# Query projection ahead of the attention, instead of between its steps

## The edit

All eight query units run in a row before the first pair, and nothing of them is left between the steps of the attention. The table keeps seven blocks of the output projection, in pairs 6 and 7. Keys and gate sums of a pair count on one semaphore and its values on another; keys of pair t+2 load once the scores of pair t have been read, values of pair t+1 once the products of pair t-1 are done. `qT` holds all pairs; four instead of six attention outputs have buffers of their own, the others go to `xh` and `xl`. Units 2 to 7 of the output projection and the first two of the next feed-forward use four PSUM places instead of two.

```diff
-FILL = ((2, 2, 2, 2),) * 5 + ((2, 1, 1, 1), (1, 1, 1, 0), (2, 2, 2, 1))
-APART = 6
+FILL = ((0, 0, 0, 0),) * (PAIRS - 2) + ((0, 2, 2, 1), (0, 0, 1, 1))
+APART = 4
-PAIR_LOADS = 8
+KEY_LOADS, VALUE_LOADS = 5, 3
...
-            def pair(t, b):
-                got = pair_in[b]
+            def keys(t):
+                b, got = t % 2, keys_in[t % 2]
...
+            def values(t):
+                b, got = t % 2, values_in[t % 2]
                 sp.dma_start(vp[:, b, 0:4, :], prompt_values[t]).then_inc(got, 16)
...
             for t in range(PAIRS):
-                if t < 4:
-                    load(first["q"] + 4 + t, t, q_w[4 + t], KD)
-                else:
-                    load(first["fox_out"] + t - 4, t - 4, out_w[t - 4], KD)
+                if 0 < t < PAIRS - 1:
+
+                    sp.wait_ge(av_done, 2 * t)
+                    values(t + 1)
                 if t + 2 < PAIRS:
 
-                    sp.wait_ge(av_done, 2 * (t + 1))
-                    pair(t + 2, t % 2)
+                    sp.wait_ge(qk_done, 7 * t + 7)
+                    sp.wait_ge(max_ready, 9 * t + 9)
+                    keys(t + 2)
...
-            ahead(first["q"] + 2)
+            for n in range(2, PAIRS + 2):
+                ahead(first["q"] + n)
             cached_keys(0)
             cached_keys(1)
             for t in range(PAIRS):
...
-                if t < PAIRS - 1:
-                    ahead(first["q"] + t + 3)
...
-            take_q(0, pair_psum(0))
-            take_q(1, pair_psum(2))
+            for n in range(PAIRS):
+                if n:
+                    split_lo(dve, u + n + 2, None, (n + 2) % 4, KD)
+                take_q(n, unit_psum(n))
             for t in range(PAIRS):
...
-                if t < PAIRS - 1:
-                    split_lo(dve, u + t + 3, None, (t + 3) % 4, KD)
-                if t < 5:
-                    take_q(t + 2, pair_psum(0))
...
             unit(QU + 1, 1, KD, xh, xl, spread_rstd)
+            for n in range(2, PAIRS):
+                unit(QU + n, n % 4, KD, xh, xl)
...
-            fill(0, 0)
             pe.wait_ge(kTc_ready, 2)
             for t in range(PAIRS):
-                pe.wait_ge(taken, QU + max(t + 1, 2))
+                if t == 0:
+                    pe.wait_ge(taken, QU + PAIRS)
                 scores(t)
...
-                unit(FU + n, n % 4, KD, fox_hi, fox_lo)
-            ffn("ffn2_1")
+                unit(FU + n, n % 4, KD, fox_hi, fox_lo, ring=DEEP)
+            ffn("ffn2_1", after_two=False)
```

More of the change, by code:

```diff
@@ L243, in encoder @@
         ftok = sb("kv", "ftok", [P, TT, FOX_HEADS])
-        qT = sb("fox", "qT", [P, 4, T])
+        qT = sb("fox", "qT", [P, PAIRS, T])
         kTp = sb("fox", "kTp", [P, 2, T])
@@ L371, in encoder @@
         cum_stored = sem("cum_stored")
-        pair_in = [sem(f"pair_in{i}") for i in range(2)]
+        keys_in = [sem(f"keys_in{i}") for i in range(2)]
+        values_in = [sem(f"values_in{i}") for i in range(2)]
         ck_in = sem("ck_in")
@@ L511, in pair @@
                 sp.dma_start(vp[:, b, 5, :], old_values[t]).then_inc(got, 16)
+            keys(0)
             sp.dma_start(ckp[:, :, :], A["cache_k"][0].rearrange("n (t e) d -> n t (e d)", e=2)).then_inc(ck_in, 16)
-            pair(0, 0)
-            pair(1, 1)
+            keys(1)
+            values(0)
+            values(1)
+            for n in range(4):
+                load(first["q"] + 4 + n, n, q_w[4 + n], KD)
             out_w = tiles_of(A["fox_w_out"][0])
+            for n in range(4):
+                load(first["fox_out"] + n, n, out_w[n], KD)
             for t in range(PAIRS):
-                if t < 4:
-                    load(first["q"] + 4 + t, t, q_w[4 + t], KD)
-                else:
-                    load(first["fox_out"] + t - 4, t - 4, out_w[t - 4], KD)
+                if 0 < t < PAIRS - 1:
+                    sp.wait_ge(av_done, 2 * t)
+                    values(t + 1)
                 if t + 2 < PAIRS:
-                    sp.wait_ge(av_done, 2 * (t + 1))
-                    pair(t + 2, t % 2)
+                    sp.wait_ge(qk_done, 7 * t + 7)
+                    sp.wait_ge(max_ready, 9 * t + 9)
+                    keys(t + 2)
             for s in range(4):
@@ L1163, in take_q @@
                 dve.wait_ge(unit_done, first["q"] + n + 1)
-                nc.vector.scalar_tensor_tensor(qT[:, n % 4, :], place, (D // FOX_HEADS) ** -0.5,
+                nc.vector.scalar_tensor_tensor(qT[:, n, :], place, (D // FOX_HEADS) ** -0.5,
                                                rstd[:, :], ALU.mult, ALU.mult).then_inc(taken, 1)
@@ L1172, in max_heads @@
             def max_heads(t):
-                dve.wait_ge(pair_in[t % 2], 16 * PAIR_LOADS * (t // 2 + 1))
+                dve.wait_ge(keys_in[t % 2], 16 * KEY_LOADS * (t // 2 + 1))
                 for e, i in MAX_ORDER:
@@ L1228, in _ @@
                 normalise_sample(t)
-                if t == 6:
-                    take_q(7, pair_psum(0))
                 copy_second(t, 1)
-                if t < PAIRS - 1:
-                    split_lo(dve, u + t + 3, None, (t + 3) % 4, KD)
-                if t < 5:
-                    take_q(t + 2, pair_psum(0))
             prompt_lo(PAIRS - 1)
@@ L1240, in take_fox @@
                 n = 4 * i + s
-                take_h(first["fox_out"] + n, s, n, 1.0, G_FFN2 + KD if n < APART else None)
+                take_h(first["fox_out"] + n, s, n, 1.0, G_FFN2 + KD if n < APART else None, DEEP)
             section(dve, "fox_out", split_lo, take_fox)
@@ L1505, in last_out, with ffn @@
                 turn(KD - 1)
-            def ffn(name, norm=True):
+            def ffn(name, norm=True, after_two=True):
                 for part, (j0, n) in enumerate(FF_PARTS):
-                    units(f"{name}_in{part}", xh, xl, x_arrives() if part == 0 else None, norm and part == 0, DEEP, part == 0)
+                    units(f"{name}_in{part}", xh, xl, x_arrives() if part == 0 else None, norm and part == 0, DEEP, after_two and part == 0)
                     n0 = n_act[0]
@@ L1735, in blocks_of @@
                     mm.then_inc(unit_done, 1)
-            n_fill = [2 * KD]
+            n_fill = [PAIRS * KD]
             def fill(t, slot):
@@ L1746, in fill @@
                         pe.wait_ge(taken, QU + n)
[L1747 to L1751, removed]
+                    pe.wait_ge(fox_ready, 2 * k + 2)
+                    blocks_of(QU + n, 0, fox_hi, fox_lo, k, k + 1)
             def scores(t):
                 b = t % 2
-                pe.wait_ge(pair_in[b], 16 * PAIR_LOADS * (t // 2 + 1))
+                pe.wait_ge(keys_in[b], 16 * KEY_LOADS * (t // 2 + 1))
                 if t:
@@ L1765, in scores @@
                         bank, c0 = S_PLACE[e][i]
-                        nc.tensor.matmul(ps[:, bank, c0:c0 + KEYS[i]], qT[r, t % 4, P * i:P * i + P], kTp[r, b, 0:KEYS[i]],
+                        nc.tensor.matmul(ps[:, bank, c0:c0 + KEYS[i]], qT[r, t, P * i:P * i + P], kTp[r, b, 0:KEYS[i]],
                                          start=True, stop=False)
@@ L1778, in scores_sample @@
                 for r in rows:
-                    nc.tensor.matmul(ps[r, 7, 0:PAST], qT[r, t % 4, TP:T], kTc[r, t, :], start=True, stop=True)
+                    nc.tensor.matmul(ps[r, 7, 0:PAST], qT[r, t, TP:T], kTc[r, t, :], start=True, stop=True)
                 for r in rows:
-                    nc.tensor.matmul(ps[r, 7, PAST:PAST + TS], qT[r, t % 4, TP:T], kTp[r, b, TP:T], start=True, stop=False)
+                    nc.tensor.matmul(ps[r, 7, PAST:PAST + TS], qT[r, t, TP:T], kTp[r, b, TP:T], start=True, stop=False)
                 for r in rows:
@@ L1806, in values @@
             def values(t):
+                pe.wait_ge(values_in[t % 2], 16 * VALUE_LOADS * (t // 2 + 1))
                 if t + 1 < PAIRS:
```

## The program it belongs to

```python
def fox_mixer(h, w_q, w_out, k, v, cumf, kpos, qpos, c_q):
    q = (h @ w_q).reshape(B, L, FOX_HEADS, FOX_DH)       # 1024 -> 16 heads x 64
    ...
    o = lax.map(lambda a: fox_block(a[0], a[1], a[2], k, v, cumf, kpos), blocks)
    return o.reshape(B, L, FOX_W) @ w_out

def fox_block(q_blk, c_blk, qpos, k, v, cumf, kpos):
    s = jnp.einsum('bqhd,bkhd->bhqk', q_blk, k) * (FOX_DH ** -0.5)
    s = s + c_blk[..., None] - cumf[:, :, None, :]       # forget gates (transposes left out)
    s = jnp.where(qpos[:, None] >= kpos[None, :], s, -jnp.inf)
    return jnp.einsum('bhqk,bkhd->bqhd', jax.nn.softmax(s, axis=-1), v)
```

## Where the time went without the edit

| | before |
|---|---|
| median of the timed runs | 2633.97 us |
| profiled execution, its own time | 2630.49 us |
| span of the profile | 2628.3 us |
| TensorE (PE) matmul busy | 2555.7 us, 97% |
| VectorE (DVE) busy | 1044.4 us, 40% |
| ScalarE (ACT) busy | 677.3 us, 26% |
| the chain that ended last | PE 93%, DVE 4%, ACT 2% |

### One profiled run, no edit

One profiled execution on the slowest core, in us unless ns is written; L12 is line 12 of the kernel. 1 busy time (PEld: TensorE's weight loads), 2 busy tenths in 40 slices (PEclk: granted clock), 3 DMA queues, 4 the chain that ended last, 5 costly groups with the idle time before them and its releaser, 6 DMA issues.

```text
span 2628.3 us, 43815 instructions
## 1 busy us (share of the span) xinstructions
PE 2555.7 (97%) x18716; PEld 2452.9 (93%) x18716; DVE 1044.4 (40%) x1516; ACT 677.3 (26%) x943; POOL 361.4 (14%) x284
## 2 busy tenths in 40 slices
PE   8999999999999999999999989999999889999998
PEld 7999999979797978999999989999998779999998
DVE  4332334544445445332334333323335644332333
ACT  3221222121212222221222232212223532221222
POOL 3100113110111103100113221100121012100112
PEclk9999999999999999999999999999999999999999
DMA  4232233222222213232232432322323332232331
GB/s 138 80 100 65 84 92 89 78 71 66 73 71 79 68 52 93 80 105 64 81 93 77 137 102 80 92 85 73 88 81 90 105 90 73 87 101 61 88 94 47
DMA packets 392437, 221.70 MB, mean 84 GB/s; under 512 B 7968, under 2 KB 383616, under 8 KB 392304
## 3 DMA queue, kind: packets, MB, share of 16 engines
q1 hardware_dynamic: 387472, 205.13, 27.0%
q0 software_dynamic: 4640, 14.58, 1.7%
q10 hardware_dynamic: 192, 0.04, 0.0%
HBM read 206.01 MB, written 13.71 MB: 84 GB/s over the span
## 4 chain that ended last, share of the span: by engine, by line
PE 93%; DVE 4%; ACT 2%; issue 1%; DMA 0%; SPq 0%; ACTq 0%; POOL 0%; DVEq 0%; POOLq 0%
PE ps L1414 85%; PE ps L1586 1%; DVE wl L546 1%; PE ps L1642 1%; PE ps L1766 1%; PE ps L1578 1%; DVE xl L827 1%; PE ps L1817 1%; ACT wh L541 1%; PE ps L1794 1%; DVE h L858 0%; PE ps L1596 0%; PE ps L1676 0%; ACT xh L582 0%; PE ps L1635 0%
## 5 line engine op out<-in xcount | busy, mean ns | idle before, releaser
L546 DVE TENSOR_TENSOR wl<-raw,wh 128x1024 fp32r<-128x1024 f32 (+3 forms) x352 | 452.9, 1287 | 1324.6 <-ACT wh L541 1324.6
L1414 PE MATMUL ps<-xh,wl 128*128 128x288 f32 x4000 | 863.3, 298 | 6.2 <-DVE xl L827 4.6
L1414 PE MATMUL ps<-xh,wh 128*128 128x288 f32 x4000 | 853.9, 295 | 0.0
L1414 PE MATMUL ps<-xl,wh 128*128 128x288 f32 x4000 | 853.8, 295 | 0.0
L541 ACT CAST wh<-raw 128x1024 fp32r<-128x1024 f32 (+3 forms) x352 | 375.8, 1068 | 1201.3 <-PE ps L1414 1201.3
L1414 PEld LDWEIGHTS ps<-xh,wl 128*128 128x128 f32 x4000 | 643.3, 189 | 15.0 <-issue 8.1
L1414 PEld LDWEIGHTS ps<-xl,wh 128*128 128x128 f32 x4000 | 644.0, 189 | 0.0
L1414 PEld LDWEIGHTS ps<-xh,wh 128*128 128x128 f32 x4000 | 643.8, 189 | 0.0
L1310 POOL TENSOR_TENSOR rsilu<-silu,rstd 128x576 f32<-128x576 f32 x88 | 125.8, 1429 | 1275.2 <-ACT silu L593 1275.2
L1414 PE MATMUL ps<-actl,wh 128*128 128x288 f32 x1408 | 301.0, 295 | 0.0
L1414 PE MATMUL ps<-acth,wl 128*128 128x288 f32 x1408 | 301.0, 295 | 0.0
(11 more groups left out here) (225 smaller groups left out, 1596.1 us busy)
## 6 DMA issues: line engine op xcount, KB each, us to landing
raw<-in_ffn_w_in SPq DMA_DIRECT2D x176, 512.0 KB, 3.8
raw<-in_ffn_w_out SPq DMA_DIRECT2D x32, 768.0 KB, 4.8
raw<-in_ret_w_in SPq DMA_DIRECT2D x48, 512.0 KB, 3.9
raw<-in_ffn_w_out SPq DMA_DIRECT2D x32, 640.0 KB, 4.4
raw<-in_ret_w_out SPq DMA_DIRECT2D x32, 256.0 KB, 2.7
raw<-in_fox_w_kvf SPq DMA_DIRECT2D x16, 512.0 KB, 4.0
raw<-in_fox_w_q SPq DMA_DIRECT2D x8, 512.0 KB, 4.5
bias<-cum_scratch SPq DMA_DIRECT2D x16, 256.0 KB, 3.5
```

The costliest lines, as they stand in the source:

```text
L546: nc.vector.tensor_tensor(wl[:, s % SPLIT, 0:kt, :], raw[:, s, 0:kt, :], wh[:, s % SPLIT, 0:kt, :].bitcast(F32), ALU.subtract).then_inc(lo ...
L1414: mm = nc.tensor.matmul(out[:, a:z], w, x[:, a:z], start=start and n == 0, stop=stop and n == len(terms) - 1)
```

## Measured

The kernel now needs 0.88% more time.

The changed kernel took 2657.75 us, the median of 4 runs (2651.68 to 2658.69), against 2634.35 us before (4 runs): a ratio of 1.0088, 95% interval 1.0069 to 1.0108. It is slower by 23 us (23.4).

The account below looks back on a forecast made before the run. The prediction took each attention pair to be bound by a chain over three engines. +15 us for five pairs less 3 us back gave +12, the clock +10: 2656 us, range 2642 to 2676, chance of slower 0.87.

Parts of the forecast that it names:

- The mechanism: Second layer's attention: a pair is a chain over three engines, so removing 6.3 us of blocks can't shorten it by 6.3.
- The chain: Second layer's attention: one pair of heads without the fills and weight splits between its steps, estimated at 14.3 us.
- the cost of the move: Five full attention pairs: 14.3 + 6.3 - 17.6 = 3.0 us more each, 15 us in all.
- The loads: Late pairs: separate semaphores and earlier loads end 7.1 us of waits; 3 us back, with moved fills and deeper ring.
- two smaller things: The moved fills and the deeper ring of the output units, counted with the loads in 3 us back.
- its three terms: Attention: +15 us for five full pairs, 3 us back for loads, fills and ring, +10 us for the clock.
- The clock: Attention pairs: with about 10 us of TensorE work in 14.3, a lower granted clock costs 1.3 us a pair, +10 us.
- The deeper PSUM ring of the output units: Output units: counted with the loads and the moved fills in 3 us back.
- The other side: Attention: splits gone from ScalarE and VectorE, pairs close up to about 11 us at full clock, 2625 us; chance of faster 0.06.

## Review

### Why the prediction was right, and which of its terms were not

**The cause.** The change is slower because it moves 46 blocks of the query projection, 36.5 us of TensorE work, out of the gaps of the attention, where most of it cost nothing, into a row ahead of it, where all of it counts. With the new loads in both and the clock at 1.00 in nearly all of the attention, the stage took 136.7 us with the blocks between the steps and 163.1 us with all of them in the row: 26.4 us for the move by itself. On top, TensorE, left idle in the gaps, was granted a lower clock: 173.6 us, against 163.1 us with blocks nobody reads in the gaps, so 10.5 us (2.7 of them in the last pair, whose gap no block fills; only 7.8 are shown to come from the filled gaps). The new loads gave back 14.8 us (151.6 to 136.7 us in the kernel before). These are three steps from one kernel to the next, so their sum, 26.4 + 10.5 - 14.8, must be the 22.0 us by which the stage grew. The timed medians, measured apart from the traces, give the same steps as 26.7, 10.2 and 13.5 us, and 23.4 in all; and with the old loads put back into the changed kernel the stage grew by 15.8 us, close to the 14.8.

**The mechanism was right.** The prediction said that a pair can't shrink by all of the 6.3 us that its eight blocks take, since what stands between two scores is a chain over three engines. With the new loads and at full clock, a pair took 15.89 us with eight blocks (TensorE busy for all of it) and 13.54 us with three (busy for 12.20). Eight blocks out, and the pair is 2.35 us shorter at most; 6.35 us reappear in the row. Putting 16 blocks back into the gaps behind the products with the values, two or three to a pair, brought the kernel from 23.4 us above the one before to 1.2 us: 12.8 us came from the shorter row and 9.7 us from the attention, where no pair got longer and the clock of pairs 1 to 5 rose to 1.00.

**The chain was overestimated and the cost of the move underestimated.** For a pair without blocks the prediction took 14.3 us, added 6.3 for its blocks in the row, and took off the 17.6 us that a pair lasted before: +3.0 us a pair, 15 in all. The chain is 13.54 us long. But a part of the 17.6 us was a wait for loads; without it the same pair takes 15.89 us. A pair so loses 13.54 + 6.35 - 15.89 = 4.0 us, which is 16 us in the four pairs that held eight blocks. Pair 0, counted as the fifth, held only six, since two stood ahead of its scores already, and lost 3.0 us. With 4.7 us in the late pairs and 2.4 us in which TensorE now waits ahead of pair 0 for the last scaled queries, that is 26 of the 26.4 us, against the 15.

**The loads were worth five times as much.** The prediction counted 3 us back, together with two smaller things, from the 7.1 us that the profile put down to loads ahead of two late pairs. The loads also held up the earlier pairs, where the profile named the scaled queries: ahead of pair 4 those were done at 2068.70, and the scores began at 2069.56. The last load that these scores counted on was issued at 2065.17, after seven others since 2061.53, and took 4.3 us to land: 2069.47. With the loads alone changed, the wait was gone and the pair took 15.89 us. So both the landing in the trace and this run show that the load was the releaser. The Trainium skill, "Perfetto Trace Analysis", section "Per-instruction lifecycle: what the profiler-reported window actually captures", says that the semaphore wait, and for a DMA the whole movement of data, lie outside the recorded window. This case agrees: the row of that load's issue lasts 0.58 us, its landing 4.3. Of the 14.8 us, 2.5 were the clock of the last pair, 0.87 before and 1.00 without the waits.

**The two errors cancelled.** The cost of the move was put 11 us too low and the gain from the loads 12 us too low, so the sum came within 2 us of the measured time. That is luck: of its three terms only the clock had the right size.

**The clock was sized right in all, not pair by pair.** 1.3 us a pair and 10 us in all were predicted. Pairs 1 to 5 took 15.10 us on average against 13.54 us at clock 1.00, 1.56 us a pair and 7.8 together; 2.7 us more lie in the last pair, and pairs 0 and 6 show none in this comparison. The size came from one window of the kernel before with a clock of 0.81, and that the same would happen in every pair was a guess that held in pairs 1 to 5.

**The deeper PSUM ring of the output units gave nothing.** Behind the last products the four kernels with it took 488.7 to 492.0 us, the two without it 487.7 and 487.8.

**The other side.** The way to 2625 us, in which neighbouring pairs close up to 11 us, didn't happen: no run has a pair from 1 on below 13.5 us. The scores of the next pair wait for the last copies of the present one; in the changed kernel TensorE stood idle for that copy ahead of six of the seven later pairs, 0.60 to 0.65 us each.

### What to carry to other kernels

Work that stands in the gaps of a chain is to be priced by what it adds to the period, not by its duration: here eight blocks of 6.35 us added 2.35, and three added nothing. Before a period is compared, find out whether something else sets it; a wait for several semaphores is put down to one, so set the landing of the loads beside it, and change the loads alone to prove it. And idle TensorE can be paid twice, in the gap and in the clock behind it, so a gap that can't be closed is best filled with work that is needed anyway: the fastest kernel here keeps the fills and takes only the new loads (2618.76 us).

### What the runs showed of the hardware

A gap of 2.7 us in every pair was enough to lower the granted clock. With the gap open it was 0.78 to 0.89 in pairs 1 to 5, ten transposes took up to 2.39 us instead of 1.31, and every second pair was 0.6 to 1.2 us longer than its neighbours (15.55 and 15.69 against 14.97, 14.77 and 14.51); with the gap filled it was 1.00 and each pair 13.54 us, and 10 us of the kernel's time came back by making TensorE do more. A single such gap did not always lower it: the last pair had 2.7 us open in each of three kernels, and its clock was 0.82 with all query units in the row, 0.90 with two of them back in the gaps, and 1.00 with blocks nobody reads in the earlier gaps. The Trainium skill, "TensorE: Matmul & The Clock Gate", Part 1, names two states of the gate, 1.2 and 2.4 GHz, with nothing between; the two durations fit that, 2.39 being 1.8 times 1.31. Its section on the oscillation of the gate describes a kernel that falls back to the low rate at each wait for a load. Here the wait is for ScalarE and VectorE, and the trace shows a fall as well, to a granted clock of 0.78 to 0.89 in pairs 1 to 5.

Eight loads of a pair, issued one behind the other, are a chain of their own: 3.6 us from the first issue to the last (2061.53 to 2065.17), and 4.3 us more to the landing of the last, 7.9 us in all. With the keys apart from the values, their issue came early enough for every pair.
